# A hybrid backbone step: the own 52 tokens of layer 1 folded over both partition halves

### What is the reference?

```python
def hyena_mixer(h, p):
    u = centred_dwconv3(h @ w_in + b_in, conv_w, conv_b)
    x0, x1, v = jnp.split(u, 3, axis=-1)
    zin = (x1 * v).astype(jnp.float32)
    filt_f = jnp.fft.rfft(hyena_filters(L, f_w1, f_b1, f_w2, f_b2, f_w3, f_freq), axis=0)
    conv = jnp.fft.irfft(jnp.fft.rfft(zin, n=2 * L, axis=1) * filt_f, n=2 * L, axis=1)[:, :L]
    y = conv + zin * bias.astype(jnp.float32)
    return (x0 * y.astype(h.dtype)) @ w_out

def peer_ffn(h, w_q, sub_keys, u_tab, v_tab):
    ...
    q = (xb @ w_q).reshape(TOKEN_BLOCK, PEER_HEADS, 2, PEER_DKEY // 2)
    s = jnp.einsum('thpd,hpnd->thpn', q, sub_keys).astype(jnp.float32)
    s1, i1 = lax.top_k(s[:, :, 0], PEER_TOPK)
    s2, i2 = lax.top_k(s[:, :, 1], PEER_TOPK)
    cand = (s1[..., :, None] + s2[..., None, :]).reshape(TOKEN_BLOCK, PEER_HEADS, PEER_TOPK * PEER_TOPK)
    ...
    top_s, pos = lax.top_k(cand, PEER_TOPK)
    idx = jnp.take_along_axis(cidx, pos, axis=-1)
    g = jax.nn.softmax(top_s, axis=-1).astype(xb.dtype)
    act = jax.nn.gelu(jnp.einsum('thkd,td->thk', u_tab[idx], xb))
    return jnp.einsum('thk,thkd->td', g * act, v_tab[idx])
```

### What does the change do?

From layer 1's own tokens on, channels 0 to 511 of a token lie on partition t and channels 512 to 1023 on partition 64 + t (heads 0 to 3 and 4 to 7 in the picking). The pairs of products write PSUM partitions 0 to 63 and 64 to 127. x0 and the inverse transform are computed with tokens on the output partitions and then transposed. The spectra's products are written out as eight terms, whose sum the inverse product forms in PSUM; its matrix has signs folded in and comes by a DMA of its own. One query job goes to a place outside the ring. Key and transform jobs load half their former width. The spread tables are gone; the spread reads a column of a constant.

```diff
+APART = JOB["wq", 1]
...
+    elif _j == APART:
+        _slot = RING
...
-        spread = [xs[0:MINE].rearrange("p a k t -> p (a k t)").rearrange("p (t c) -> p t c", c=P),
-                  vs[0:MINE].rearrange("p a k t -> p (a k t)").rearrange("p (t c) -> p t c", c=P)]
-        SPREAD = 4096 // P
...
-            return ring[:, SLOT_OF[job], :]
+            return area(8192, SLOT) if SLOT_OF[job] == RING else ring[:, SLOT_OF[job], :]
...
+                if j == APART:
+                    sp.wait_ge(s("spectra_ready"), 4)
+                width = SLOT // 2 if j in (JOB["dft", 1], JOB["keys", 0], JOB["keys", 1]) else SLOT
+                src = io["dft"] if j == JOB["dft", 1] else io["stream"][j][:, 0:width]
+                sp.dma_start(slot(j)[:, 0:width], src).then_inc(s("landed%d" % SLOT_OF[j]), 16)
...
-            step = chain(pool, "spectra_chain")
-            pool.wait_ge(s("filters_transformed"), 1)
...
+            bank_full(pool, "x0", 0)
+            pool.dma_start(inverse, io["inverse"]).then_inc(s("inverse_in"), 16)
             pool.wait_ge(s("conv_out"), 1)
-            nc.gpsimd.memset(adiag, 0.0).then_inc(s("spread_ready"), 1)
-            for n, part in enumerate(spread):
-                t0, t1 = SPREAD * n, min(MINE, SPREAD * (n + 1))
-                nc.gpsimd.tensor_copy(part[:, 0:t1 - t0, :], bc(ident[0:MINE, t0:t1], P)).then_inc(s("spread_ready"), 1)
+            nc.gpsimd.memset(adiag, 0.0).then_inc(s("adiag_zeroed"), 1)
...
             b = bank_free(pe, "x0", 0)
             pe.wait_ge(s("hsel_ready"), 1)
-            for g in range(8):
-                if g % 4 == 0:
...
+            w = []
+            for h in range(2):
+                landed(pe, JOB[("in", 1)] + 4 + h)
+                w.append(slot(JOB[("in", 1)] + 4 + h).rearrange("p (k n) -> p k n", k=KD))
+            for k in range(KD):
+                for h in range(2):
+                    ins = mm(b[HALF[h], :], hsel[:, k, :], w[h][:, k, :], start=k == 0, stop=k == KD - 1)
+                    if k == 0 and h == 0:
                         hand_back(ins)
             full(ins, 0)
 
             filter_sums(1)
+            copied(pe, "x0", 0)
+            for h in range(2):
+                b = bank_free(pe, "x0T", 1 + h)
+                for m in range(4):
+                    ins = nc.tensor.transpose(b[:, m * LANE:(m + 1) * LANE], x0_s[HALF[h], m * P:(m + 1) * P],
+                                              stacked[HALF[h], :])
+                    if m == 0 and h == 0:
+                        hand_back(ins, 2)
+                full(ins, 1 + h)
...
-            Gi = dft[:, 2048:2048 + 4 * MINE].rearrange("p (a f) -> p a f", a=4)
...
+            transform("zF", [(Fz, lambda t, h: z[:, t, 512 * h:512 * h + 512])],
+                      [(2 * (n % 2) + n // 2 % 2, n // 4, n) for n in range(8)])
+            b = bank_free(pe, "xmine", 6)
+            for t in range(TILES):
+                for h in range(2):
+                    ins = mm(b[HALF[h], :], mine[:, t, 1:1 + LANE], x[:, t, 512 * h:512 * h + 512],
+                             start=t == 0, stop=t == TILES - 1)
+                    if t == 0 and h == 0:
+                        hand_back(ins)
+            full(ins, 6)
+            gate_rows("gate1")
+            pe.wait_ge(s("inverse_in"), 16)
+            pe.wait_ge(s("spectra_ready"), 2)
+            b = bank_free(pe, "conv", 5)
+            for n, i in enumerate((0, 2, 4, 6, 1, 3, 5, 7)):
+                if n == 0:
+                    pe.wait_ge(s("spectra_ready"), 3)
+                if n == 4:
+                    pe.wait_ge(s("spectra_ready"), 4)
+                for h in range(2):
+                    ins = mm(b[HALF[h], :], inverse[:, i, :], spectra[:, i, 512 * h:512 * h + 512],
+                             start=n == 0, stop=n == 7)
+            full(ins, 5)
+            copied(pe, "conv", 5)
             for h in range(2):
-                b = bank_free(pe, "xmine", 6 + h)
-                for t in range(TILES):
...
+                b = bank_free(pe, "convT", h)
+                for m in range(4):
+                    ins = nc.tensor.transpose(b[:, m * LANE:(m + 1) * LANE], conv_s[HALF[h], m * P:(m + 1) * P],
+                                              stacked[HALF[h], :])
+                full(ins, h)
             pe.wait_ge(s("conv_out"), 1)
+            w = []
             for j in range(2):
                 landed(pe, JOB[("out", 1)] + j)
-                w = slot(JOB[("out", 1)] + j).rearrange("p (k n) -> p k n", k=KD)
-                b = bank_free(pe, "out1", 2 + j)
+                w.append(slot(JOB[("out", 1)] + j).rearrange("p (k n) -> p k n", k=KD))
+            b = bank_free(pe, "out1", 2)
+            for k in range(KD):
+                for j in range(2):
+                    ins = mm(b[HALF[j], :], ymine[:, k, :], w[j][:, k, :], start=k == 0, stop=k == KD - 1)
+            full(ins, 2)
+
+            pe.wait_ge(s("x_squares"), NORM_NO["norm1b"] + 1)
+            b = bank_free(pe, "sumsq", 3)
+            for h in range(2):
+                ins = mm(b[HALF[h], 0:1], stacked[:], stat[:, 0:1], start=True, stop=True)
+            full(ins, 3)
+            pe.wait_ge(s("normed"), NORM_NO["norm1b"] * TILES + 1)
+            for h in range(2):
+                b = bank_free(pe, "norm1b", 4 + h)
+                for m in range(4):
+                    ins = nc.tensor.transpose(b[:, m * LANE:(m + 1) * LANE], xn[HALF[h], m * P:(m + 1) * P],
+                                              stacked[HALF[h], :])
+                    if m == 0 and h == 0:
+                        hand_back(ins, 2)
+                full(ins, 4 + h)
+            for h in range(2):
+                copied(pe, "norm1b", 4 + h)
+            b = bank_free(pe, "tokens", 6)
+            for k in range(4):
+                for h in range(2):
+                    ins = mm(b[HALF[h], k * P:(k + 1) * P], hm[:, 4 * h + k, :], ident[:], start=True, stop=True)
+            full(ins, 6)
+            pe.wait_ge(s("subkeys_in"), 2)
+
+            def own_queries(j):
+                w = []
+                for h in range(2):
+                    landed(pe, JOB["wq", 1] + 2 * j + h)
+                    w.append(slot(JOB["wq", 1] + 2 * j + h).rearrange("p (k n) -> p k n", k=KD))
+                b = bank_free(pe, "wk1", j)
                 for k in range(KD):
-                    ins = mm(b[0:MINE, :], ymine[:, k, :], w[:, k, :], start=k == 0, stop=k == KD - 1)
-                    if k == 0:
-                        hand_back(ins)
+                    for h in range(2):
+                        ins = mm(b[HALF[h], :], hm[:, k, :], w[h][:, k, :], start=k == 0, stop=k == KD - 1)
+                        if j == 0 and k == 0 and h == 0:
+                            hand_back(ins)
+                full(ins, j)
+
+            def own_query_columns(j):
+                copied(pe, "wk1", j)
+                for h in range(2):
+                    g = GROUPS["q1T"][2 * j + h]
+                    b = bank_free(pe, "q1T", g)
+                    for a in range(4):
+                        ins = nc.tensor.transpose(b[:, a * LANE:(a + 1) * LANE], q1[HALF[h], j, a * P:(a + 1) * P],
+                                                  stacked[HALF[h], :])
+                        if a == 0 and h == 0:
+                            hand_back(ins, 2 - j)
+                    full(ins, g)
+
+            def own_scores(j):
+                for h in range(2):
+                    copied(pe, "q1T", GROUPS["q1T"][2 * j + h])
+                b = bank_free(pe, "keys1", 2 + j)
+                for a in range(4):
+                    for h in range(2):
+                        side = 8 * h + 4 * j + a
+                        ins = mm(b[HALF[h], a * P:(a + 1) * P], qT1[:, side, :], subkeys1[:, side, :],
+                                 start=True, stop=True)
                 full(ins, 2 + j)
-
-
...
+            own_queries(0)
+            own_query_columns(0)
+            own_scores(0)
+            own_queries(1)
+            own_query_columns(1)
+            own_scores(1)
...
-            pe.wait_ge(s("spread_ready"), 3)
-            pe.wait_ge(s("token_parts"), 2)
+            pe.wait_ge(s("adiag_zeroed"), 1)
+            pe.wait_ge(s("token_parts"), 1)
             for t in range(MINE + LAG):
                 if t < MINE:
                     at_least(pe, "dotted", t - 1)
-                    for h in range(2):
-                        for part in range(2):
-                            ins = mm(psum[:, 4 + 2 * (t % 2) + h, :], spread[t // SPREAD][:, t % SPREAD, :],
-                                     us[0:MINE, 0, part, 512 * h:512 * h + 512], start=part == 0, stop=part == 1)
+                    for part in range(2):
+                        for h in range(2):
+                            ins = mm(psum[:, 4 + 2 * (t % 2) + h, :], stackr[HALF[h], t:t + 1].to_broadcast([LANE, P]),
```

(184 more changed lines are left out.)

226 lines of the change are left out of this document (67 added, 159 removed), and 4 rows, old and new, of the table STAGES.

### What does the profiler show before the change?

One profiled execution on the slowest core, in us unless ns is written; L12 is line 12 of the kernel. 1 busy time (PEld: TensorE's weight loads), 2 busy tenths in 40 slices (PEclk: granted clock), 3 DMA queues, 4 the chain that ended last, 5 costly groups with the idle time before them and its releaser, 6 DMA issues.

```text
span 1826.2 us, 31857 instructions; the slowest of 8 cores (1794.8 to 1826.2 us)
## 1 busy us (share of the span) xinstructions
PE 1558.7 (85%) x13148; PEld 1252.1 (69%) x13148; DVE 999.0 (55%) x2584; ACT 370.2 (20%) x991; POOL 425.8 (23%) x380
## 2 busy tenths in 40 slices
PE   4887859898785899999999999999968977838986
PEld 1843438884772799999999999999866644313332
DVE  1845285543488666656666666664259441463432
ACT  2422242220531211111111111111064111200000
POOL 0700002310520122222222222222044021025551
PEclk9886669998896599999999999999989986959998
DMA  9667040001545479999999999999652303539993
GB/s 288 192 186 230 0 139 4 4 3 59 185 163 213 163 273 327 317 319 328 320 329 315 333 321 330 318 323 333 241 187 95 138 1 121 202 98 327 323 317 136
DMA packets 58913, 388.01 MB, mean 212 GB/s; under 512 B 8445, under 2 KB 9214, under 8 KB 43794
## 3 DMA queue, kind: packets, MB, share of 16 engines
q1 hardware_dynamic: 20018, 244.15, 38.1%
q0 software_dynamic: 38752, 141.83, 24.6%
HBM read 385.38 MB, written 0.57 MB: 211 GB/s over the span
## 4 chain that ended last, share of the span: by engine, by line
PE 67%; DVE 15%; DMA 10%; ACT 3%; issue 3%; POOL 1%; another core or an unknown queue 0%; SPq 0%; DVEq 0%; ACTq 0%
PE psum L1017 17%; PE psum L1028 16%; PE psum L838 6%; DMA ring<-in_stream 5%; DMA ring<-in_u_rows,shared 4%; PE psum L667 4%; PE psum L994 3%; PE psum L675 2%; PE psum L1275 2%; PE psum L1146 2%; PE psum L1217 2%; PE psum L1267 1%; DVE arena L1856 1%; PE psum L624 1%; PE psum L1188 1%
## 5 line engine op out<-in xcount | busy, mean ns | idle before, releaser
L1017 PE MATMUL psum<-hT,ring 128*128 128x176 f32 x2048 | 355.6, 318 | 2.4 <-DMA ring<-in_stream 1.7
L1028 PE MATMUL psum<-shared,ring 128*128 128x176 f32 x2048 | 336.6, 314 | 0.0
L1017 PEld LDWEIGHTS psum<-hT,ring 128*128 128x128 f32 x2048 | 314.3, 192 | 2.9 <-DMA ring<-in_stream 1.9
L1028 PEld LDWEIGHTS psum<-shared,ring 128*128 128x128 f32 x2048 | 311.6, 190 | 0.0
L1760 DVE TENSOR_REDUCE arena<-psum 128x128 f32<-128x384 f32 x154 | 85.9, 558 | 190.1 <-PE psum L994 172.5
L557 POOL DMA_INDIRECT arena<-in_u_rows,shared x80 | 76.1, 951 | 350.7 <-DVE arena L1768 349.7
L838 PE MATMUL psum<-arena 64*64 64x64 f32 x3200 | 113.4, 223 | 28.7 <-DVE stat L1522 21.1
L838 PEld LDWEIGHTS psum<-arena 64*64 64x64 f32 x3200 | 107.8, 138 | 32.4 <-DVE stat L1522 21.1
L1968 DVE SCALAR_TENSOR_TENSOR arena<-ring,psum 128x1024 f32<-128x1024 f32 x52 | 63.5, 1221 | 112.4 <-DMA ring<-in_u_rows,shared 83.3
L2271 ACT ACTIVATE shared<-psum 128x176 f32<-128x176 f32 x128 | 40.7, 318 | 405.3 <-PE psum L1017 405.3
L557 POOL DMA_INDIRECT arena<-in_v_rows,shared x80 | 75.1, 939 | 168.0 <-DVE shared L1776 141.4
(11 more groups left out here) (412 smaller groups left out, 2203.3 us busy)
## 6 DMA issues: line engine op xcount, KB each, us to landing
ring<-in_stream SPq DMA_DIRECT2D x114, 2048.0 KB
ring<-in_dft SPq DMA_DIRECT2D x1, 2048.0 KB
arena<-in_u_rows,shared POOLq DMA_INDIRECT x80
arena<-in_v_rows,shared POOLq DMA_INDIRECT x80
arena<-in_filter POOLq DMA_DIRECT2D x1, 1216.0 KB, 8.0
x<-in_x SPq DMA_DIRECT2D x1, 1024.0 KB, 20.6
arena<-in_window POOLq DMA_DIRECT2D x1, 1024.0 KB, 16.4
ring<-in_u_rows,shared POOLq DMA_INDIRECT x52
```

The lines of the kernel that those rows point to most:

```text
L1017: ins = mm(psum[:, HBANK[n % 2], 0:DENSE], u[:, k * P:(k + 1) * P], hT[:, k, 0:DENSE], start=k == 0, stop=k == KD - 1)
L1028: ins = mm(psum[:, c // 2, DENSE * (c % 2):DENSE * (c % 2 + 1)], v[:, c * P:(c + 1) * P], gw[:, n % 2, :], start=n == 0 and c % 2 == 0, st ...
```

### How long did it take before?

| | |
|---|---|
| median of 3 (us) | 1829.63 |
| lowest to highest | 1823.09 to 1834.06 |
| profiled execution | 1828.11, span of its slowest core 1826.2 |
| spans of the 8 cores | 1794.8 to 1826.2 |
| PE, DVE busy share of the span | 85%, 55% |
| x0 product begins | 1423.4 |
| query products begin | 1551.8 |
| first gather issued | about 1626 |
| last VectorE instruction ends | 1813.5 |
| TensorE per token in the gather, late, granted clock 1.00 | 1.12 (spread) and 1.85 (sum) |
| the same near 1780, granted clock 0.75 in that stretch | 2.00 and 3.32 |
| moved in the gather, 1640 to 1780 | 313 to 340 GB/s for most slices |

### What was expected?

It took layer 1's last 400 us as mostly 52-token matrix products with VectorE stretches between, then a gather filling the DMA engines. Terms summed to minus 72.5 us, plus 3 for lower clock, giving 1760 us, range 1743 to 1783.

### What happened to the run time?

New time over old: 0.967, so faster.

The changed kernel took 1776.84 us (median of 5 runs, 1758.96 to 1867.34) where the kernel before took 1829.63 us. The ratio is 0.967, 95% interval [0.963, 0.971]: about 60 us less. In two of the five runs one die had a lower clock (1798.72 and 1867.34 us), and the ratio leaves them out; the three others took 1759.0, 1762.2 and 1776.8 us.

What follows compares the result with a forecast made beforehand.

Steps and rivals of the forecast that it cites:

- x0: x0 product in layer 1: 14.2 us becomes eight pairs of 0.85 us, with transposes about 8.5, so 5.5 us less.
- From the end of z's transform to the output product: VectorE spectrum work and inverse product: products follow TensorE from PSUM, inverse halves; about 13 of 36 us remain, 22 less.
- The output product: Output product of layer 1: 16.4 us becomes about 7.5, 9 us less.
- Norm, queries and first sort: Ahead of choosing: norm and sum 2 us less; queries, scores, first sort 15 less, including about 5 of new waits.
- Choosing: Choosing ahead of the gather: VectorE work halves, 10 us less.
- Lower clock: More idle TensorE may drop to the lower clock, 0.50 granted while idle: 3 us more.
- the gather: Gather's DMA-bound middle stays; its last 10 us, TensorE alone, are removed by halved products: 9 us less.
- The way to a slower kernel: Gather pairs don't overlap, clock stays at half: 5.3 us TensorE per token, kernel about 1865 us; slower given 0.03.

### Why was the prediction right, and where it missed?

The forecast was 1760 us (range 1743 to 1783) and faster. The measured ratio times 1829.63 is 1770 us. The main cause of the gain is the one named: from the x0 product to the first gather the chain of waits alternates between matrix products and VectorE work. The change about halves both, and hides the products of the spectra behind the transform of z. That stretch fell from 202.7 to 141.8 us by the mean of the 8 cores, 61 of the 63 us that the stages show. The forecast had put 60.5 us there.

Three parts of it were undone one by one. With the products of the two column halves one after the other, the stages from x0 to the last addition took 25 us more. With VectorE's sorts done twice, they took 11 us more up to the gather. With the spectra's products held until the transform was over, they took 11 us more; of the 12 us on core 1, 2.6 are products at the lower clock. The rest was not undone by itself: VectorE's smaller work in choosing, and a spectrum stage with fewer products and none beside GpSimd.

Point by point, on core 1, whose chain was used:
- x0, put at 5.5 us less: 14.2 us became 7.0 and 0.4 for transposes, 6.8 less.
- From the end of z's transform to the output product, put at 22 less, with 13 of 36 us left (which would be 23 less). The start was misread: at 1488.3 VectorE's products began, but TensorE transformed until 1493.3. Counted from the transform's true end, 30.8 us became 12.5, 18.3 less. Another 3.2 us came from the stretch ahead, the selection of z's own tokens and the transform, 20.8 us before and 17.6 after; before, the granted clock in it was 0.50 from 1475 to 1480. So the sum of 22 came out partly by luck. By the mean of the 8 cores that stretch fell by 1.7 us, as six cores had the low clock there before and two after.
- The output product, put at 9 less: 16.4 us became 7.1, 9.3 less.
- Norm, queries and first sort, put at 17 less with a new wait of 5 us for a weight: 59.4 us became 42.9, 16.5 less. The wait was 4.9 us, and handing the output projection's ring slots back at an earlier product took 3.6 us off the stage by the mean of the 8 cores.
- Choosing, put at 10 less: 25.9 us became 16.8, 9.1 less.
- Lower clock, put at 3 more: the first query product, behind the wait for its weight, took 9.2 us and the second 6.9, so 2.3. This is contained in the 42.9 us.

The step that missed is the gather. The forecast took its last 10 us, TensorE alone with idle DMA engines, as time that halved products remove, 9 us less. On core 1 the stage did fall by 8.5 us, from 187.7 to 179.2 (to the last VectorE instruction). But the mean of the 8 cores was 180.1 us before and 177.9 after, 2.2 less. What can be gained is only in what is left when the DMA engines fall quiet (busy for less than a tenth of the time). On core 1 that was 12.9 us before and 4.2 after. On the seven other cores it was 6.3 to 8.3 us before, and by the mean of all eight it fell from 7.9 to 5.3. The time from the first gather to the quiet of the DMA engines did not fall: 172.2 us before, 172.6 after. So the term was taken from the one core whose tail and whose gather were longest, 186.3 us by the measure of the mean. Its granted clock was 0.74 and 0.75 from 1770 to 1790, where a token took TensorE 5.3 us in place of 3.0; that this made its tail the longest is likely, and not shown. With 2 in place of 9 the sum gives 1767 us, close to the 1770 measured.

The chain of waits misleads here. On three cores of the kernel before it ends with a transfer and 2.8 us of products behind it, here on core 0 (start us, us, what):

```profile
1774.69 13.09 DMA ring<-in_u_rows,shared
...
1787.81 1.23 DVE arena L1968 x2
...
1789.16 2.79 PE psum L1275 x6
```

On the five others it ends in 10 to 37 us of products without a transfer between them, here on core 4:

```profile
1786.13 1.85 PE psum L1275 x4
1787.98 1.12 PE psum L1267 x4
1789.11 6.16 PE psum L1275 x14
```

Yet the DMA engines of core 4 worked on beside these products until 8.0 us before the last addition, so shorter products could not remove the 37 us. After the change every core's chain ends with a transfer and 1.9 to 3.6 us of products behind it, as on core 1:

```profile
1725.49 11.06 DMA ring<-in_u_rows,shared
...
1736.58 1.23 DVE arena L2011 x2
...
1737.93 1.95 PE psum L1311 x8
```

With the gather's products unpaired again, TensorE was busy for 113 us of 140 in place of 84 (125 before), and the stage grew by only 1.2 us, less than it scatters between kernels with the same loop (177.4 to 181.2 us).

The way to a slower kernel, pairs that don't overlap in the gather and a clock at half, did not come: even unpaired the gather stayed bound by DMA, with a granted clock of 0.94.

What stays open: in the after profile x0 began 5 us later than before by the mean of the cores (1415.8 against 1410.5), in work that the change hardly touches; in the other profiles of changed kernels it began at 1410.4 to 1415.6, so this is partly the scatter of runs, and no run settles it.

That column halves run side by side is also what the Trainium skill states in "TensorEngine Tiling (Array Packing)", section Key Properties: different tiles can load weights and multiply in parallel. This case agrees: 7.0 us for a block of 32 instructions side by side, 12.2 us one half after the other.

### What carries over to other kernels?

Where few tokens leave half of the partitions idle, fold them: a block of 32 instructions alternating between two column halves took 7.0 us in place of 12.2, and a VectorE search over 128 keys took 0.28 us for 52 partitions and 0.29 us for 128, with twice the lists. Let VectorE take the transform's results straight from PSUM, bank by bank while it runs, and let TensorE add up the terms. Before a tail is put into a sum, look at whether the other cores have it, and at how long the DMA engines work on beside it; and when products shrink, hand weight slots back as early as their last reader allows, as the next weights come onto the path.

### What did the runs show of the hardware?

- VectorE operations on 128x512 elements with both inputs in SBUF took 0.69 us alone and 1.63 to 1.75 us while GpSimd did the same kind of work beside them. The Trainium skill, "GPSIMD Engine Reference", section 1. Specifications, names the SBUF interfaces as shared with VectorE, with contention for instructions of two SBUF inputs; the trace before agrees. In the changed kernel one input lies in PSUM and GpSimd is idle there, so no run tells which of the two matters.
- Products of one column half followed each other at 0.43 us, but at the border between the halves they overlapped again, so blocks of 32 instructions with one half behind the other took 12.1 to 12.3 us and not 13.8.
- After a wait of 4.9 us for a weight the granted clock was 0.50, and a block that takes 6.9 us at full clock took 9.2. After 9.6 us without a product, with the spectra's products held back, it was 0.50 too, and 1.87 us of products took 3.68. In the gather the mean granted clock fell from 0.98 to 0.88 when TensorE's busy time fell from 125 to 84 us of 140, and the DMA engines moved the same 322 to 326 GB/s.
- A gather bound by DMA took 172 us from its first issue until the DMA engines fell quiet, with TensorE busy for 84, 113 or 125 us of 140; only the 5 to 8 us behind it moved.
